# A two-layer hybrid decoder trunk: initial transfers in two queues, GLU rows sent with history columns, and a new order in the first mixing stage and in the samples' norm

## The edit

The first tile's x goes out in two queues: even chunks from SyncE, odd chunks from ScalarE, ahead of the parameters. GpSimd waits for the first chunk of x and then issues all eight first weight loads, and the later ones do not wait for the second tile's x. The first pass's squares have twelve buffers of their own (XQ) in place of three. The second tile's norm is placed ahead of the rest, its A projections come before u, and the first of them is computed side by side as the rows of N arrive; DG's building is cut into pieces between the GLU steps. GLU rows have a tile of their own with 132 columns, four of them history, and are shuffled with these; the shuffle's return of group 1 is issued ahead of group 2's departure. The first pass adds its row sums for the LayerNorm on GpSimd as the other passes do. Its second window mean comes later on VectorE. In passes with samples, ScalarE copies C's projections ahead of the samples' root. A small Ln is placed after the last gate.

```diff
-    def squares(t):
-        return [("sq", "nx", c, t) for c in range(8)]
+    def sq(t, *cs):
+        return [("sq", "nx", c, t) for c in cs]
+
+    def sums(t, *cs):
+        return [("sum", "nx", c, t) for c in cs]
     def rest(t):
-        return [("sum", "nx", c, t) for c in range(8)] + [("norm", "nx", 0, t)] + [("nm", "nx", c, t) for c in range(8)]
-
-    out = [s for c in range(8) for s in (("sq", "nx", c, t_a), ("sum", "nx", c, t_a))] + rest(t_a)[8:]
-    out += [("u", "", i, t_a) for i in range(2)] + [("a", "", 0, t_a)] + squares(t_b)[:NSQ] + [("a", "", j, t_a) for j in (1, 2)]
-    out += [s for c in range(8) for s in ([("sq", "nx", c, t_b)] if c >= NSQ else []) + [("sum", "nx", c, t_b)]] + rest(t_b)[8:]
-    return out + [("u", "", i, t_b) for i in range(2)] + [("a", "", j, t_b) for j in range(3)]
+        return [("norm", "nx", 0, t)] + [("nm", "nx", c, t) for c in range(8)]
+
+    out = [s for c in range(8) for s in sq(t_a, c) + sums(t_a, c)] + rest(t_a)
+    out += [("u", "", i, t_a) for i in range(2)] + [("a", "", 0, t_a)] + sq(t_b, 0, 1) + [("a", "", 1, t_a)] + sq(t_b, 2, 3, 4)
+    out += [("a", "", 2, t_a)] + sq(t_b, 5, 6, 7) + sums(t_b, *range(8)) + rest(t_b)
+    return out + [("a", "", j, t_b) for j in range(3)] + [("u", "", i, t_b) for i in range(2)]
...
-        return ("x_in%d" % c, t.idx) if t.idx == 0 else ("x_in_t%d" % t.idx,)
+        return ("x_in%d_t%d" % (c, t.idx),) if t.idx < 2 else ("x_in_t%d" % t.idx,)
...
-        self.MIX = carve("R", [8, SEGW], BF16)
+        self.GLU = carve("R", [3, 8, 132], BF16)
+        early = at["R"] = self.mix_at(8) * 2
...
+        self.XQ = [carve("R", [512], BF16, lo=sums + i * 1024) for i in range(12)]
...
-            out += [("c", 0, tiles[0]), ("ln", 0, None)] + [("c", 0, t) for t in tiles[1:]] + [("silu", 0, None)]
+            out += [("c", 0, tiles[0]), ("ln", 0, None)] + [("c", 0, t) for t in tiles[1:]]
+            out += ([("ln_s", 0, None)] if seg else []) + [("silu", 0, None)]
...
+        def fresh_rows(t):
+
+            def rows(k):
+                pe.wait_ge("n", "nx", -1, k, t.idx)
+                return self.N[:, k, t.lo:t.lo + t.w]
+            return rows
...
+                if n == 0 and m == 0 and t is SEG_TILES[0][1]:
+                    side_by_side([ag, av], fresh_rows(t), t.w, range(8), "all")
+                    return
...
-            if n > 0 and g == 5:
+            if g == 5:
                 pe.wait_ge("ln_acc", n)
-            rows = [self.YQ[:, q, :] for q in range(g * 4, g * 4 + 4)]
-            if n > 0:
-                rows = [self.ACC[:, a, :] for a in range(4)] + rows if g == 5 else []
-            for a, row in enumerate(rows):
-                ins = nc.tensor.matmul(self.PB[self.bank_of[("ln_s", n)]][:, 0:128], self.BKF[:], row,
-                                       start=(a == 0 and (n > 0 or g == 0)), stop=(g == 5 and a == len(rows) - 1))
-            if g == 5:
+                for a in range(8):
+                    row = self.ACC[:, a, :] if a < 4 else self.YQ[:, 16 + a, :]
+                    ins = nc.tensor.matmul(self.PB[self.bank_of[("ln_s", n)]][:, 0:128], self.BKF[:], row, start=(a == 0), stop=(a == 7))
                 ins.then_inc(*M.inc("mm", "ln_s", n))
...
+        def ln_root(n, sfx, rstd):
+            act.wait_ge("var" + sfx, n)
+            nc.scalar.activation(rstd, rstd, AF.Ln, bias=self.CST[:, 0:1]).then_inc(*M.inc("lnvar" + sfx, n))
+            act.wait_ge("lnvar" + sfx, n)
+            nc.scalar.activation(rstd, rstd, AF.Exp, scale=-0.5).then_inc(*M.inc("rstd" + sfx, n))
+
         def ln(n, seg):
             warm(AF.Ln)
-            for sfx, bank, m2, rstd, cols in (("", "ln_s", self.M2, self.RSTD, 128),
-                                              ("_s", "ln_ss", self.LNS[:, 0, :], self.LNS[:, 1, :], 16))[:1 + seg]:
-                nc.scalar.activation(m2, psum(bank, n)[:, 0:cols], AF.Square).then_inc(*M.inc("m2" + sfx, n))
-                act.wait_ge("var" + sfx, n)
-                nc.scalar.activation(rstd, rstd, AF.Ln, bias=self.CST[:, 0:1]).then_inc(*M.inc("lnvar" + sfx, n))
-                act.wait_ge("lnvar" + sfx, n)
-                nc.scalar.activation(rstd, rstd, AF.Exp, scale=-0.5).then_inc(*M.inc("rstd" + sfx, n))
+            nc.scalar.activation(self.M2, psum("ln_s", n)[:, 0:128], AF.Square).then_inc(*M.inc("m2", n))
+            ln_root(n, "", self.RSTD)
+            if seg == 1:
+                nc.scalar.activation(self.LNS[:, 0, :], psum("ln_ss", n)[:, 0:16], AF.Square).then_inc(*M.inc("m2_s", n))
+            else:
+                warm(AF.Tanh)
+
+        def ln_samples(n):
+            ln_root(n, "_s", self.LNS[:, 1, :])
             warm(AF.Tanh)
...
+                if what == "ple" and m == 7 and t is SEG_TILES[1][-1]:
+                    warm(AF.Ln)
+
+        t = SEG_TILES[0][0]
+        for c in range(1, 8, 2):
+            nc.scalar.dma_start(out=self.H[:, c, t.h0:t.h0 + t.w], in_=self.xt[:, c, t.h0:t.h0 + t.w]).then_inc(*M.dma("x_in%d_t0" % c))
+        nc.scalar.dma_start(out=self.PRM[:], in_=self.prm).then_inc(*M.dma("prm_in"))
         act.wait_ge("consts")
         nc.scalar.activation(self.CST[:, 2:3], self.CST[:, 1:2], AF.Ln).then_inc(*M.inc("table"))
-        act.wait_ge("halves")
...
+                    if n == 0 and t.li:
+                        warm(AF.Ln)
                     inverse(kind, n - 1, t)
-                    if n > 0 and t is SEG_TILES[PASSES[n - 1][1]][-1]:
+                    if n == 0 or t is SEG_TILES[PASSES[n - 1][1]][-1]:
...
+            if n == 0:
+                act.wait_ge("halves")
...
+        def build_diag(l, j, half=None):
+
+            q, nq = (j * 8, 8) if half is None else (j * 8 + 4 * half, 4)
+            ins = nc.vector.tensor_tensor(self.DG[:, q:q + nq, :, :].rearrange("p q d (r c) -> p (q d r) c", c=16),
+                                          self.MSK[:].unsqueeze(1).broadcast_to([128, nq * 40, 16]),
+                                          self.WT[:, q * 40:(q + nq) * 40].unsqueeze(2).broadcast_to([128, nq * 40, 16]), op=ALU.mult)
+            if half != 0:
+                ins.then_inc(*M.inc("diag", l, j))
...
-                ins = nc.vector.memset(self.GQ[:, :, 0:4], 0.0)
+                ins = nc.vector.memset(self.GLU[:, :, :, 0:4], 0.0)
             else:
-                ins = nc.vector.tensor_copy(self.GQ[:, :, 0:4], self.GC[:])
+                ins = nc.vector.tensor_copy(self.GLU[:, :, :, 0:4], self.GC[:])
...
-            nc.vector.scalar_tensor_tensor(self.MIX[:, j, t.lo:t.lo + t.wp], s[:, 0:t.wp], 1.0, av[:, 0:t.wp],
-                                           op0=ALU.add, op1=ALU.mult).then_inc(*M.inc("glu", n, j, t.idx))
+            nc.vector.scalar_tensor_tensor(self.GLU[:, j, t.s0:t.s0 + t.ph, 4:132], s[:, 0:t.wp].rearrange("p (s m) -> p s m", s=t.ph), 1.0,
+                                           av[:, 0:t.wp].rearrange("p (s m) -> p s m", s=t.ph), op0=ALU.add, op1=ALU.mult
+                                           ).then_inc(*M.inc("glu", n, j, t.idx))
...
-                    for j in range(3):
-                        dve.wait_ge("gq%d" % j, n)
-                    nc.vector.tensor_copy(self.GC[:], self.GQ[:, :, 128:132]).then_inc(*M.inc("gc", n))
+                    dve.wait_ge("glu", n, 2, tiles[-1].idx)
+                    nc.vector.tensor_copy(self.GC[:], self.GLU[:, :, :, 128:132]).then_inc(*M.inc("gc", n))
...
-                if n == 0 and g in (1, 3):
-                    window_means(n, seg, 1 if g == 1 else 0)
+                if n == 0 and g == 3:
+                    window_means(n, seg, 1)
...
             conv_c(n, l, seg, 0)
+            if n == 0:
+                window_means(n, seg, 0)
             gated_a(n, 0)
...
-                        build_diag(0, j)
+                    build_diag(0, 0)
+                if n == 0 and what == "a" and (m, t.li) in ((0, 0), (0, 1), (1, 1)):
+                    if t.li == 0:
+                        build_diag(0, 1)
+                    else:
+                        build_diag(0, 2, m)
...
-        load(0)
-        load(1)
-        pool.wait_ge("x_in7", 0)
-        for i in range(2, NSLOT):
+        pool.wait_ge("x_in0_t0")
+        for i in range(NSLOT):
             load(i)
         nc.gpsimd.dma_start(out=self.PW[:], in_=self.pw).then_inc(*M.dma("pw_in"))
-        pool.wait_ge("x_in_t1")
...
+                if i - 10 == begin[0]:
+                    pool.wait_ge("tw", 0, 1)
+                    add_conv(0)
...
-            for c in range(8):
+            for c in range(0, 8, 1 if t.idx else 2):
                 nc.sync.dma_start(out=self.H[:, c, t.h0:t.h0 + t.w], in_=self.xt[:, c, t.h0:t.h0 + t.w]
-                                  ).then_inc(*(M.dma("x_in%d" % c, t.idx) if t.idx == 0 else M.dma("x_in_t%d" % t.idx)))
+                                  ).then_inc(*(M.dma("x_in%d_t%d" % (c, t.idx)) if t.idx < 2 else M.dma("x_in_t%d" % t.idx)))
...
+            sp.wait_ge("glu_past", n)
```

(54 more changed lines are left out.)

7 lines of the change are left out of this document (removed).

## What the kernel has to compute

```python
def trunk_layer(h, ...):
    z = rms_norm(h, g_mix) @ w_in
    a_v, a_g, u_b, c_b, c_c, c_x = jnp.split(z, ...)
    glu = a_v * jax.nn.sigmoid(a_g)                               # A: 384 channels
    ya = causal_depthwise_conv(concat([st_a, glu]), conv_a_w) + conv_a_b      # width 31
    out_a = jax.nn.silu(layer_norm(ya, ln_a_g, ln_a_b))
    pooled = multiscale_pool(concat([st_p, u_b]), pos0)           # B: trailing means over 2/4/8/16
    out_b = einsum("btgc,gcd->btgd", pooled, pool_w) * pool_scale
    out_c = c_b * causal_depthwise_conv(concat([st_c, c_c * c_x]), conv_c_w)  # C: width 3
    h = h + concat([out_a, out_b, out_c]) @ w_out
    h = h + square(relu(rms_norm(h, g_mlp) @ w_up)) @ w_down
    h = h + sigmoid(rms_norm(h, g_ple) @ w_ple_gate) * (p_i @ w_ple_proj)
    return h, new_a, new_p, new_c
# two layers on the prompts (no history) and on the samples (with history), then a final rms_norm
```

## The kernel as it stood

| what | value |
|---|---|
| time, median of 3 runs | 1560.29 us (1557.44 to 1561.73) |
| profiled execution: its time, its span | 1554.25 us, 1553.2 us on the slowest core |
| TensorE (PE) busy | 1478.5 us, 95% of the span |
| VectorE (DVE), ScalarE (ACT), GpSimd (POOL) busy | 761.5, 571.9, 443.9 us |
| PE busy from 0 to 60 us, granted clock, DMA engines' busy share | 32.88 us, 0.91, 0.81 |
| PE busy from 60 to 140 us, granted clock | 71.35 us, 0.98 |
| PE busy from 380 to 480 us (second pass, mixing), granted clock | 91.72 us, 0.97 |

### Profiler output for the unedited kernel

The page is one execution under the profiler, slowest core; times in us unless marked ns, Lnnn a source line. Parts: engine busy times, 40 slices in busy tenths (PEclk is TensorE's granted clock), DMA queues, the critical chain, the costliest instruction groups (busy, mean ns, idle before and its releaser), DMA issues.

```text
span 1553.2 us, 25547 instructions; the slowest of 8 cores (1540.0 to 1553.2 us)
## 1 busy us (share of the span) xinstructions
PE 1478.5 (95%) x8696; PEld 840.4 (54%) x8770; DVE 761.5 (49%) x1318; ACT 571.9 (37%) x1135; POOL 443.9 (29%) x661
## 2 busy tenths in 40 slices
PE   4799999999899999999999999999998999999996
PEld 1354444445665666666565544444566566666654
DVE  4464433432876444372368444343187644433267
ACT  2355543002253653211235544300225365321045
POOL 1514351112612551111441625111161255111110
PEclk9899999999999999999999999999999999999998
DMA  8727554455536548435466455445553754553643
GB/s 174 132 60 173 78 92 70 88 80 88 103 57 98 78 69 150 70 57 94 72 104 115 72 83 90 73 85 80 89 104 64 93 78 68 87 84 81 124 109 111
DMA packets 116636, 142.74 MB, mean 92 GB/s; under 512 B 50496, under 2 KB 59616, under 8 KB 116448
## 3 DMA queue, kind: packets, MB, share of 16 engines
q0 software_dynamic: 59408, 106.08, 45.0%
q1 hardware_dynamic: 57104, 35.04, 8.3%
HBM read 232.13 MB, written 16.95 MB: 160 GB/s over the span
## 4 chain that ended last, share of the span: by engine, by line
PE 86%; DVE 5%; DMA 4%; issue 3%; ACT 1%; SPq 0%; DVEq 0%; POOL 0%; ACTq 0%; POOLq 0%
PE pb L471 49%; PE pb L696 28%; PE pb L484 5%; DMA R<-gd 2%; PE pb L509 1%; DMA WS<-w_in 1%; PE pb L554 1%; PE pb L569 1%; DMA H<-xt 1%; DVE H L929 1%; DVE RS L1089 1%; DVE RS L1090 0%; DVE R L1074 0%; DVE R L1100 0%; SPq L1377 0%
## 5 line engine op out<-in xcount | busy, mean ns | idle before, releaser
L471 PE MATMUL pb<-N,WS 128*128 128x384 bf16 (+2 forms) x3588 | 632.2, 337 | 14.6 <-DVE R L1100 7.2
L471 PEld LDWEIGHTS pb<-N,WS 128*128 128x128 bf16 x3616 | 354.6, 98 | 284.5 <-issue 20.1
L696 PE MATMUL pb<-R,WS 128*128 128x512 bf16 (+2 forms) x2540 | 457.7, 337 | 1.1
L696 PEld LDWEIGHTS pb<-R,WS 128*128 128x128 bf16 x2560 | 250.1, 98 | 196.9 <-issue 1.0
L1180 DVE TENSOR_SCALAR pb<-pb 128x512 f32<-128x512 f32 (+2 forms) x320 | 189.4, 596 | 257.5 <-PE pb L471 238.6
L781 ACT ACTIVATE SQ<-H 128x512 bf16<-128x512 f32 (+2 forms) x256 | 139.5, 547 | 446.7 <-DVE H L1187 390.5
L881 ACT ACTIVATE R<-pb 128x512 bf16<-128x512 f32 (+2 forms) x320 | 162.1, 514 | 211.6 <-DVE pb L1180 211.2
L471 PE MATMUL pb<-R,WS 128*128 128x512 bf16 (+2 forms) x1005 | 190.3, 339 | 4.1 <-ACT R L841 3.1
L1186 DVE TENSOR_TENSOR pb<-pb,RS 128x512 f32<-128x512 f32 (+2 forms) x80 | 47.6, 596 | 287.6 <-PE pb L696 287.4
L1255 POOL DMA_DIRECT2D WS<-w_down x128 | 67.7, 532 | 383.9 <-PE pb L696 285.9
L471 PEld LDWEIGHTS pb<-R,WS 128*128 128x128 bf16 x1016 | 99.6, 98 | 83.1 <-issue 6.6
(11 more groups left out here) (142 smaller groups left out, 1101.6 us busy)
## 6 DMA issues: line engine op xcount, KB each, us to landing
WS<-w_up POOLq DMA_DIRECT2D x128, 256.0 KB, 4.2
WS<-w_down POOLq DMA_DIRECT2D x128, 256.0 KB, 4.4
WS<-w_in POOLq DMA_DIRECT2D x59, 256.0 KB, 5.2
WS<-w_out POOLq DMA_DIRECT2D x32, 256.0 KB, 5.3
WS<-w_pg POOLq DMA_DIRECT2D x32, 256.0 KB, 4.4
H<-xt SPq DMA_DIRECT2D x16, 256.0 KB, 10.7
yt<-H SPq DMA_DIRECT2D x2, 2048.0 KB, 11.3
gd<-R SPq DMA_DIRECT2D x12, 256.0 KB, 2.9
```

The costliest lines, as they stand in the source:

```text
L471: ins = nc.tensor.matmul(pb[:, 0:cols], self.slot(i)[:, k0 + k, :], rhs(k), start=(at == 0), stop=(at == len(order) - 1))
L696: ins = nc.tensor.matmul(pb[:, 0:t.w], self.slot(i)[:, k, :], self.HID[:, kq * 8 + k, t.lo:t.lo + t.w], start=(kq == 0 and k == 0), stop=( ...
```

## A guess before measuring

The prediction took the kernel to be bound by TensorE, busy 95% of the span. Its terms, 10 + 3.8 + 4.4 - 5 + 3 + 1.3 = 17.5 us, took 1560.3 to 1543 us, 1532 to 1553 in 8 of 10 cases.

## Timing with the edit

The edit cost 0.89% of the run time.

The changed kernel took 1572.47 us (1571.69 to 1574.77, four runs) against 1558.87 us (1554.21 to 1561.73, four runs) of the kernel before: a ratio of 1.0089, 95% interval 1.0072 to 1.0106. It is slower by 13.6 us, where 1543 us was forecast. The profiled execution after has a span of 1570.7 us on its slowest core.

A forecast was written before the change was run, and what follows sets the result against it.

The forecast's parts named there:

- change bytes by 3% and remove a wait that costs nothing now: GLU shuffle: rows with four columns of history change bytes by 3% and remove a wait costing nothing; no term in the sum.
- The strongest way to the other side: Start: eight weight loads compete with x, which lands some 16 us later; time near 1569 us; slower was given 0.04.
- About 10 us: First pass's start: earlier weight loads and x through two queues bring back about 10 of the 36 us idle.
- The waits of 1.57 and 2.26 us before the convolution: First pass: with A ahead of u, GLU rows travel while u is computed, so these TensorE waits go; 3.8 us gained.
- The f32 sums: First pass: four of six groups of f32 row sums of 1.11 us leave TensorE for GpSimd; 4.4 us gained.
- the window mean: End of the first mixing stage: a window mean put into VectorE's chain of the C branch loses about 5 us.
- the C copies: Two passes with samples: C copies ahead of the samples' root and a table load free about 1.5 us each, 3 together.
- The table load at the end: End of the kernel: a table load of 1.28 us leaves the chain; 1.3 us gained.

## Looking back

### Why the prediction was wrong

**The main cause.** The change sends each GLU row to DRAM as 264 bytes, packed at 264 bytes, where it sent 256. These writes land late: the median of a group's departure, from issue to landing, went from 2.89 to 8.17 us, TensorE's wait for the shuffled rows from 10.4 to 34.3 us. With the 256-byte rows put back and all else of the change kept, the kernel took 1546.1 and 1547.0 us (and 1566.4 in a third run) against 1572.5 with them; with the 264-byte rows put alone into the kernel before it took 1588.9 us, a ratio of 1.0181 (1.0121 to 1.0242). So this part costs some 26 us (1572.5 - 1546.5, from two measurements) to 28 us (1.81% of the kernel before). The rest of the change gains: by 8 us in the profiled executions (1546.1 against 1554.25 us), and clear of noise with the 256-byte rows and one wait put back at the start, 1545.4 us, a ratio of 0.9903 (0.9868 to 0.9939).

**The step that failed.** The prediction said that rows with four columns of history "change bytes by 3% and remove a wait that costs nothing now", and gave the part no term. It looked at bytes, and not at where a row begins and ends in DRAM. With rows filled up to 320 bytes, which are more bytes still, departures took 4.45 us; with rows of 264 bytes placed at every 320, so that each begins evenly and ends unevenly, 6.80 us and a ratio of 1.0035 (1.0016 to 1.0054). In a pass's first departure the landing was told 0.35 us behind the last packet with 256 bytes, 0.54 with 320, 2.19 with 264 at every 320 and 2.45 with 264 packed. So it is shown that the odd 264 bytes are slow, and that evening the start gives back less than filling the row; how the memory handles them isn't. The Trainium skill, DMA: Bandwidth & Descriptors, Specifications, says that transfers below 512 bytes go by read-modify-write. Rows of 256, 264 and 320 bytes are all below, so this alone does not tell them apart, and the measurements differ by a factor of up to 2.8. The Trainium skill, Collectives: The Full Stack, Rules for kernel authors, asks for buffers aligned to 32 bytes to prevent read-modify-write. The packed rows agree with it, as 256 and 320 are multiples of 32 and 264 isn't; but rows of 264 bytes at every 320 begin so aligned and still took 6.80 us, the page speaks of collectives, and no run here tells 32 bytes from 64.

**The strongest way to the other side** was wrong too: it had x landing 16 us late behind eight weight loads, and 1569 us. That the time came near is luck: the first tile's projections start at 19.90 us, earlier than at 21.87, and the loss lies in the shuffle.

**"About 10 us" at the start,** from the first weights' 16.06 us in the chain, was too large: the second tile began at 46.70 us in place of 52.30, 5.6 us earlier. Before the change TensorE worked through 9.3 of these 16 us and stood still for weights for 2.46 and 2.64 us only; after it, still for 1.47 and 1.96. The change also lets nine later weight loads go beside the second tile's x, which lands at 42.24 us; the prediction overlooked that wait's removal. With these loads held back the second tile started at 43.92 us, but the loads then ran into the shuffle and the convolution started at 63.2 us either way.

**The waits of 1.57 and 2.26 us before the convolution** do go, as said, once the rows are of 256 bytes: it then starts at 63.23 us, with no wait ahead of its first three groups. In the changed kernel they became 3.27 and 3.40 us.

**The f32 sums, the window mean and the C copies.** The prediction let four groups of row sums leave TensorE for GpSimd (4.4 us) and allowed 5 us of loss for VectorE's chain. With the 256-byte rows the first pass's last pooling matmul comes 3.4 us earlier, where the terms for that pass added up to 10 + 3.8 + 4.4 - 5 = 13.2. In the medians of the cores the convolution starts 7.4 us earlier there (62.1 in place of 69.5 us). So with the 4.4 us some 8 us are lost behind it, not 5, and not on VectorE alone: the row sums come on GpSimd behind its sums for the window means, which start 5.2 us later with u behind A, and are ready at 82.7 us; TensorE stands still ahead of them for 3.38 us on ScalarE and 1.19 on GpSimd. The prediction took GpSimd's work as free. The second pass, with the C copies ahead, gained 2.8 us more, of which 1.5 was forecast for the copies; the fourth gained 1.0 us, the third nothing. No run has the copies alone.

**The table load at the end** was to leave the chain and bring 1.3 us, and brought little: from the fourth pass's last pooling matmul to the end it takes 347.1 us with the 256-byte rows, and took 347.7 before. The load wasn't on the chain. The root of the last tile's norm does come 1.27 us earlier (4.06 us after the last gate in place of 5.33), but VectorE, which is behind with the norms of the tile before, had waited for it at most 0.17 us.

**Where the loss grew.** The slow departures also cost TensorE its clock. Behind a wait of 3.40 us 20 small matmuls took 2.29 us and not 1.28, at a granted clock of 0.50, the lower of its two clocks (1.2 GHz), and not 1.00; and the granted clock of 410 to 435 us, the second pass's convolution, was 0.80 and not 0.93.

### What to carry to other kernels

Before a layout is widened by a few bytes, look at where each written row begins and ends in DRAM, and not only at the sum of bytes: fill the row up (1546.5 us here), or leave the odd columns out and add them on the chip (1546.1 and 1547.0). Size a term by the wait of the engine that is to be freed, and not by the length of a piece of the chain: the weights' piece was 16.06 us long, and TensorE stood still 5.1 us for it. A transfer on the critical path is to be read from issue to landing, leg by leg; here the leg that was written was slow, and the wait was shown on the leg that read it back. And when a wait in front of loads is taken away, ask which transfer those loads will now meet: held back or let go, the same nine loads met either the second tile's x or the shuffle, and the convolution started at 63.2 us both times.

### What the runs showed of the hardware

- A write of 1024 rows of 264 bytes took 8.17 us to land and one of 256-byte rows 2.89, in the median of 96 on eight cores, though a single packet takes about the same in the trace (median 19 and 18 ns). Of a pass's first writes, 32 in each kernel, the last packet was through 2.22 to 2.28 us after the issue with every kind of row, and the landing was told 0.35 us behind it with 256 bytes, 0.54 with 320 and 2.45 with 264 packed.
- The delay isn't the written rows' alone. While they were under way, the DMA engines were busy for 2.5 us at 41 to 131 GB/s, and the return of the first group, issued at 57.45 us and through by 62.2 us as well, was told to have landed at 65.50 us only.
- With 264-byte rows the first departure of a pass took 3.6 to 8.3 us to land, the third up to 17.3; that the traffic of the others makes it longer is likely, but no run here shows it for these rows. For 256-byte rows one does: beside nine weight loads the first departure took 5.3 to 8.8 us, without them 2.6.
